# The order of one expert block on ScalarE and VectorE, and a gather that skips empty places

## What was changed

ScalarE now makes the rows of block b + 1 right behind the silu, and then both halves of w3 (weight index 1). VectorE takes the low part of w1 (index 0) of block b + 1 behind the hidden values, not at the end of the step before; then the rows' low part, both halves of w3, the hidden low part, and only then the gated rows of b - 1 and w2 (index 2). In the gather, an empty place's token number is out of bounds (2048), and the transfer skips it; before, an empty place fetched row 0.

```diff
+ABSENT = 2 * SEQ
...
                 pool.indirect_dma_start(out=xr[par], out_offset=None, in_=xn2_dram,
-                                        in_offset=bass.IndirectOffsetOnAxis(ap=idc[par][:, 0:1], axis=0)
+                                        in_offset=bass.IndirectOffsetOnAxis(ap=idc[par][:, 0:1], axis=0),
+                                        bounds_check=SEQ - 1, oob_is_err=False
                                         ).then_inc(xg_in[par], 16)
...
             def block_step(b, par, first=False, nxt=True, nxt2=True):
                 silu(b, first)
                 if nxt:
-                    high(1, b + 1, halves=(0,))
                     rows_high(b + 1)
-                    high(1, b + 1, halves=(1,))
+                    high(1, b + 1)
                 hidden_high(b)
...
-            cp(tokf[:, :], toki[:, :])
+            ts(tokf[:, :], toki[:, :], -float(ABSENT), None, ALU.add)
...
-            cp(idx[:, :], SC2[:, 0:NBLK]).then_inc(idx_made, 1)
+            ts(idx[:, :], SC2[:, 0:NBLK], float(ABSENT), None, ALU.add).then_inc(idx_made, 1)
...
-            def block_step(b, r, par, first=False, nxt=True, nxt2=True, fresh=False):
+            def block_step(b, r, par, first=False, nxt=True, fresh=False):
                 hidden(b, first)
                 if nxt:
-                    low(1, b + 1, (0,))
+                    if not first:
+                        low(0, b + 1)
                     rows_low(b + 1)
+                    low(1, b + 1)
+                hidden_low(b)
                 if not first:
                     gated_rows(b - 1, r - 1 + par, 1 - par, fresh)
-                hidden_low(b)
-                if nxt:
-                    low(1, b + 1, (1,))
                 low(2, b)
-                if nxt2:
-                    low(0, b + 2)
```

More of the change, by code:

```diff
@@ L1522, in _ @@
                 block_step(2 * q + 1, q, 1)
-            block_step(NE - 2, NE // 2 - 1, 0, nxt2=False)
-            block_step(NE - 1, NE // 2 - 1, 1, nxt=False, nxt2=False)
+            block_step(NE - 2, NE // 2 - 1, 0)
+            block_step(NE - 1, NE // 2 - 1, 1, nxt=False)
             dve.wait_ge(extra_made, 1)
```

## The computation

```python
g_logits = (ht @ w_group + b_group); grp = argmax(g_logits)          # top-1 of 4 groups
top_v, top_i = lax.top_k(e_sel, 2)                                    # top-2 of the group's 8 experts
gate = softmax(top_v) * p_grp
...
def run_block(args):
    xb, e = args
    return (jax.nn.silu(xb @ w1[e]) * (xb @ w3[e])) @ w2[e]           # 1024 -> 512 -> 1024, float32
...
out = zeros.at[tok_sorted].add(y * wt)                                # 2048 assignments, 32 experts
x = x + g2 * out
```

## Baseline

| what | value |
|---|---|
| time, median of 3 runs | 1433.22 us |
| the profiled execution's own time / its span | 1435.01 / 1433.1 us |
| TensorE busy | 1219.1 us (85%) |
| VectorE busy | 935.7 us (65%) |
| ScalarE busy | 804.1 us (56%) |
| expert_weights loads (210 of 1024 KB), issue to landing, median | 7.7 us |
| expert_out stores (35 of 512 KB), median | 5.9 us |
| waits for SyncE's queue, 760 to 1300 us: on VectorE expert_weights_low | 441.3 us |
| ScalarE's longest waits there: silu on TensorE | 51.9 us, 29 times |
| VectorE's longest wait there: rows_T_low on ScalarE | 44.6 us, 28 times |
| TensorE's longest wait there: PJ on VectorE rows_T_low | 24.7 us, 28 times |

### Profiler output for the unedited kernel

One profiled execution on the slowest core, in us unless ns is written; L12 is line 12 of the kernel. 1 busy time (PEld: TensorE's weight loads), 2 busy tenths in 40 slices (PEclk: granted clock), 3 DMA queues, 4 the chain that ended last, 5 costly groups with the idle time before them and its releaser, 6 DMA issues.

```text
span 1433.1 us, 15187 instructions
## 1 busy us (share of the span) xinstructions
PE 1219.1 (85%) x5220; PEld 880.4 (61%) x5220; DVE 935.7 (65%) x1222; ACT 804.1 (56%) x1062; POOL 82.9 (6%) x150
## 2 busy tenths in 40 slices
PE   1789899999999999753699999999999999997850
PEld 1545464646566564532477877777777877776630
DVE  5296542444444342348388999888888898986638
ACT  1042135253443524420578888888888888875716
POOL 1000000000000000000000000000000000000013
PEclk9998699999999999775799999999999999999975
DMA  8935512121303010512499999999999999979657
GB/s 317 381 124 177 205 59 59 59 73 45 109 8 118 1 45 0 220 55 108 149 365 389 386 387 383 392 387 392 397 385 386 385 385 389 386 292 389 228 193 305
DMA packets 74709, 340.74 MB, mean 238 GB/s; under 512 B 10018, under 2 KB 10546, under 8 KB 47540
## 3 DMA queue, kind: packets, MB, share of 16 engines
q1 hardware_dynamic: 59028, 282.63, 51.5%
q0 software_dynamic: 9456, 35.13, 7.0%
q10 hardware_dynamic: 6192, 22.55, 3.9%
HBM read 300.97 MB, written 39.32 MB: 237 GB/s over the span
## 4 chain that ended last, share of the span: by engine, by line
PE 55%; ACT 18%; DVE 17%; issue 6%; DMA 3%; SPq 1%; ACTq 0%; DVEq 0%; POOL 0%
PE PJ L832 25%; PE PJ L657 9%; PE SC L776 8%; ACT rows_T L1023 7%; ACT expert_weights_high L1015 6%; PE PJ L681 4%; DVE rows_T_low L1479 3%; ACT rows_T_high L1027 2%; DVE expert_weights_low L1216 1%; DMA mixer_tiles<-in_w_ada 1%; PE PJ L694 1%; PE SC L635 1%; PE OB L664 1%; DVE mixer_tiles L1157 1%; DVE gate_rows L1157 1%
## 5 line engine op out<-in xcount | busy, mean ns | idle before, releaser
L1216 DVE TENSOR_TENSOR expert_weights_low<-expert_weights,expert_weights_high 128x2048 fp32r<-128x2048 f32 x210 | 469.0, 2289 | 37.8 <-ACT expert_weights_high L1015 37.8
L1015 ACT ACTIVATE expert_weights_high<-expert_weights 128x2048 fp32r<-128x2048 f32 x210 | 393.4, 1907 | 72.9 <-DVE expert_out L1493 29.4
L832 PE MATMUL PJ<-expert_weights_high,rows_T_high 128*128 128x512 f32 x560 | 223.4, 399 | 40.3 <-DVE rows_T_low L1479 40.3
L657 PE MATMUL PJ<-mixer_weights,mixer_tiles 128*128 128x512 f32 x512 | 234.3, 612 | 0.1
L832 PE MATMUL PJ<-expert_weights_high,rows_T_low 128*128 128x512 f32 x560 | 219.5, 392 | 0.0
L832 PE MATMUL PJ<-expert_weights_low,rows_T_high 128*128 128x512 f32 x560 | 219.0, 391 | 0.0
L657 PEld LDWEIGHTS PJ<-mixer_weights,mixer_tiles 128*128 128x128 f32 x512 | 98.2, 197 | 114.5 <-issue 113.3
L832 PEld LDWEIGHTS PJ<-expert_weights_high,rows_T_high 128*128 128x128 f32 x560 | 105.8, 189 | 68.2 <-issue 34.1
L832 PE MATMUL SC<-expert_weights_high,hidden_T_high 128*128 128x512 f32 x280 | 114.3, 408 | 8.6 <-DVE expert_weights_low L1216 7.0
L832 PEld LDWEIGHTS PJ<-expert_weights_high,rows_T_low 128*128 128x128 f32 x560 | 105.8, 189 | 22.8
L832 PEld LDWEIGHTS PJ<-expert_weights_low,rows_T_high 128*128 128x128 f32 x560 | 106.1, 189 | 21.1
(11 more groups left out here) (253 smaller groups left out, 1388.4 us busy)
## 6 DMA issues: line engine op xcount, KB each, us to landing
expert_weights<-in_w SPq DMA_DIRECT2D x210, 1024.0 KB, 7.7
mixer_weights<-in_w_ada SPq DMA_DIRECT2D x11, 2048.0 KB, 9.1
expert_out_scratch<-expert_out ACTq DMA_DIRECT2D x35, 512.0 KB, 5.9
mixer_tiles<-in_x SPq DMA_DIRECT2D x16, 512.0 KB, 4.1
mixer_weights<-in_w_in SPq DMA_DIRECT2D x4, 2048.0 KB, 17.3
expert_out_scratch<-zeros POOLq DMA_DIRECT2D x4, 2048.0 KB, 10.6
mixer_weights<-in_w_out SPq DMA_DIRECT2D x2, 2048.0 KB, 7.3
x_scratch<-mixer_tiles SPq DMA_DIRECT2D x8, 512.0 KB, 2.6
```

The costliest lines, as they stand in the source:

```text
L657: last = mm(acc[:, :], hTs[:, k, :], win[:, k, c0:c0 + HALF], start=(k == 0), stop=(k == KT - 1))
L832: last = mm(acc[:, :], lhs[:, k, :], rhs[:, k, cols], start=(k == 0 and m == 0), stop=(k == k_tiles - 1 and m == 2))
L1015: f(w_hi[:, n, half], raw[:, n, half], ACT.Copy).then_inc(hi_made[n], 1)
L1216: tt(w_lo[:, n, half], raw[:, n, half], w_hi[:, n, half].bitcast(F32), ALU.subtract).then_inc(lo_made[n], 1)
```

## Expected

The prediction took the expert blocks to be bound by a loop between engines, 18.89 us a block. 31 block changes at 0.4 to 0.65 us give 12 to 20 us: 1433 - 16 = 1417 us, range 1408 to 1425 us.

## On the chip

New time over old: 1.0434, so slower.

The changed kernel takes 1496.23 us (median of 4 runs, 1493.92 to 1498.75) against 1433.72 us before: ratio 1.0434, 95% interval 1.0409 to 1.0458. That is 62.5 us slower, where 16 us faster was forecast.

The account below looks back on a forecast made before the run.

Parts of the forecast that it names:

- a loop between engines: Expert blocks: 11.2 us of up products, then 7.7 us until the next ones start, 18.89 us a block; transfers should not bind.
- VectorE's branch: Between up products, VectorE's path to rows_T_low becomes the longer one: 7.2 to 7.3 us against 7.7, block 18.4 to 18.5.
- the gap: In an expert block before the change, the 7.7 us from the up products until the next up products start.
- The sum: VectorE's branch: silu done at 0.65 us, hidden 0.68, w1's low part 4.5, rows_T_low 1.24, handovers 0.2; 7.2 to 7.3.
- The rest of VectorE's list: Two more low pairs, hidden low, gated rows, about 11 us, just fit under 11.2 us of products and the silu.
- more than a microsecond of slack: In the expert blocks after the change, ScalarE was claimed to keep over a microsecond of slack.
- The strongest way to slower: w1's raw halves freed some 5 us later, its high part waits for loads: 0.5 us more a block, 1449 us; slower 0.04.
- Without the skip of empty places: In the expert blocks, transfers might have taken part of the gain without the gather shedding 0.28 of a block's 7.34 MB.

## Afterwards

### Why the prediction was wrong

The cause of the outcome is a wait in ScalarE's list. In each block ScalarE issues the store of `expert_out`, and the store waits for VectorE's gated rows. The change put the gated rows behind both halves of w3's low part and the hidden low part on VectorE, and left the store ahead of the high parts of w2 and of the next w1 on ScalarE. ScalarE then stood idle for 5.1 us a block, and the high parts, the silu and everything behind them came late. A block took 20.91 us in place of 18.89. The 31 steps between the 32 blocks took 56.6 us more, and the step to the first extra block 5.3 us more, of a span that grew by 60.3 us (the medians of the runs differ by 62.5 us). Three runs show that it is this wait. With the store moved to the end of ScalarE's step the changed kernel took 1412.8 us in place of 1496.2. With the gated rows back in their early place on VectorE it took 1416.2 us. With the late gated rows alone in the old kernel it took 1483.1 us against 1433.7, which is 49.4 of the 62.5 us; the remaining 13 us belong to the wait together with the rest of the new order, since they too went away with it, and no run splits them further.

The Trainium skill's page "DMA: Bandwidth & Descriptors", section "Anatomy of one DMA — SWDGE (gpsimd) path", says that "any semaphore wait happens on the issuing sequencer before dispatch"; the trace agrees, since ScalarE's next work, which does not read `expert_out`, started right behind the store's issue (issued at 1006.83 us, next work at 1007.30). The same page of the Trainium skill, section "Issuing engine by pattern", puts simple loads and stores on the Sync engine. No run here shows what this store would cost there.

Point by point:

- The kernel is bound by a loop between engines, 18.89 us a block, and not by the transfers. This held. With the skip of empty places alone the transfers fell from 387 to 373 GB/s and the time stayed (1433.3 us).
- VectorE's branch (silu, hidden, w1 low, rows low) becomes the longer one, at 7.2 to 7.3 us where the gap had been 7.7, a block 18.4 to 18.5 us. In the changed kernel this did not come about, as the loop ran through the store. As a mechanism it held once the store was out of the way: the branch measured 7.0 us, the block 18.20 us. The sum had put in hidden at 0.68 and rows low at 1.24 us in full; on the chain they hold 0.60 and 1.15 us, because each instruction starts a little before the one ahead of it ends (hidden ends at 1005.85 us, the next low part starts at 1005.76).
- The rest of VectorE's list just fits under the products, and w3's low part is ready in time. With the store last it did fit: VectorE idled 1.4 us a block ahead of hidden, and the 48 up products ran in 11.19 us without a stop. But the prediction asked only when VectorE would be done with it, and never who waits for its parts. The gated rows moved from the first place behind the rows' low part to a place 5.0 us further on.
- ScalarE keeps more than a microsecond of slack. This is the step that failed. By busy time alone it is so: 67.94 of 80 us in the kernel before, 16.0 us a block, against a block of 18.4. But the prediction had no term for the store in ScalarE's list, and what the store costs is its wait and not the 0.34 us of its issue. The list of waits of the kernel before did have it: ScalarE already waited 0.8 us a block for expert_out (23.1 us in 29 times), so what expert_out came later went on to ScalarE's next work, with only the 2 us of idle time ahead of the silu to take it up. The store went out 8.32 us behind the end of the silu before the change and 12.65 us behind it after; of these 4.3 us about 2 were covered, and what is left is near the 2.02 us by which the block grew.
- The strongest way to slower is that w1's loads come late, 1449 us. The direction was that of the outcome, the mechanism was not. A load took 7.3 us to land against 7.7 before, and from 760 to 1300 us no engine of the changed kernel waited for one.
- Without the skip of empty places the transfers might have taken part of the gain. This was false. The changed kernel with the store moved to the end took 1413.6 us without the skip against 1412.8 with it.

The whole forecast lacked one term: about +2.7 us a block (20.91 - 18.20) for the store's wait.

### What to carry to other kernels

When work moves in one engine's list, look up every wait on its semaphore in the lists of the other engines, those of DMA issues too. The issue on ScalarE cost its wait of 5.1 us, not its 0.34 us, and everything behind it in the list paid. A wait of 0.8 us that was there already said that a later producer would be felt at this point at once, and that only idle time further down the engine's list could take it up. When a producer is moved later, move the store that waits for it later as well: that edit alone turned 4.3% slower into 1.5% faster here.

### What the runs showed of the hardware

**The busy share of the DMA engines was no measure of their room.** It stood at 0.98 with 387 GB/s in the kernel before, at 0.96 with 373 GB/s when the gather skipped empty places, and at full in the changed kernel with its store moved to the end, with 392 GB/s with the skip and 405 GB/s without it. The Trainium skill's "Perfetto Trace Analysis", section "Identifying the Most-Contended Engine", says that 16 DMA engines make occupancy misleading and that HBM utilization is to be read instead; these runs agree that the busy share misleads, as the transfers went from 387 to 405 GB/s at a share that had stood at 0.98.

**GpSimd's small instructions stretch beside VectorE's low parts.** The prediction did not look at this. With the store last, the addition on the block's token column ahead of the gather and the gather's own instruction took 2.2 and 2.9 us; in the kernel before they took 0.19 and 0.98 us. GpSimd's timeline, then VectorE's, of the kernel with the store last:

```profile
987.68 2.22 POOL L584 TENSOR_TENSOR block_col_copy<-block_col 128x1 int32<-128x1 int32 x1
990.04 2.92 POOL L585 DMA_INDIRECT token_rows<-xn_scratch,block_col  x1
```

```profile
987.56 4.49 DVE L1217 TENSOR_TENSOR expert_weights_low<-expert_weights,expert_weights_high 128x2048 fp32r<-128x2048 f32 x2
991.97 1.22 DVE L1480 TENSOR_TENSOR rows_T_low<-rows_T,rows_T_high 128x1024 fp32r<-128x1024 f32 x1
```

The small addition ends at 989.90, where VectorE's first low part ends (half of 4.49 us behind 987.56 is 989.8). The starts tell the same: 2.36 us from the addition's to the gather's, against 0.33 in the kernel before. The copy ahead of the addition does likewise in the other kernels: it ends at 1013.79 us in the changed kernel, where a low part ends at 1013.74, and at 990.07 in the kernel before, where one ends at 990.02. The Trainium skill's "GPSIMD Engine Reference", section "Specifications", names contention of GpSimd with VectorE instructions of two SBUF inputs, which the low parts are; the trace fits, though no run took it apart. By this trace it cost nothing here: the rows land 10.5 us after the issue (8.7 before), so at about 1000.5 us, and TensorE takes them up only behind the up products that end at 1004.5.
